# RoPE partner halves: by a permutation matmul in place of extra projection columns

### What is the reference?

```python
h = rmsnorm(x, g_pre_mix) * (1.0 + scale1) + shift1
z = h @ w_in                                  # q | k | v | lx | lg
q, k, v, lx, lg = jnp.split(z, [512, 640, 768, 1280], axis=-1)
def rot(xa, pos):                             # on each 32 of a head's 64 dims
    x1, x2 = xa[..., :16], xa[..., 16:]
    return concat([x1 * cos - x2 * sin, x2 * cos + x1 * sin])
attn = attention(rope_2d(q), rope_2d(k), v)   # windowed, with a sink
lru  = rg_lru(conv(lx)) * gelu(lg)
x = x + gate1 * rmsnorm(concat([attn, lru]) @ w_out, g_post_mix)
x = x + gate2 * rmsnorm(square(relu(h2(x) @ w_up)) @ w_down, g_post_mlp)
```

### Which lines change?

The partner columns of q and k leave the weight matrix (2560 to 1920 columns). ScalarE copies each projected chunk from PSUM to SBUF as bf16, and TensorE multiplies the copy by a 128x128 permutation matrix, loaded at the start; that product takes the place of the second projection. VectorE's work is as before. The ten chunks go through a pipeline of three stages, the latest stage first: in step k TensorE has the permutation of chunk k-2 and then the projection of chunk k, ScalarE the copy of chunk k-1.

```diff
-NEXT = 2560
+NEXT = 1920
-C_QS = 1792
-C_K = 2304
-C_KS = 2432
+C_K = 1792
...
-    wqk = carve(XA, 16384, 24576, BF16, "p (k n) -> p k n", k=8)
+    wqk = carve(XA, 16384, 14336, BF16, "p (k n) -> p k n", k=8)
...
     P.dma("pool", ident[:], ident_d, writes=[T["ident"]])
+    T["perm"] = P.tile("perm")
+    P.dma("pool", permb[:], perm_d, writes=[T["perm"]])
...
-            P.dma("pool", wqk, win_src[:, :, 1024:2560], reads=[T_gate], writes=[T["wqk"]], key=T["wqk"])
+            P.dma("pool", wqk, win_src[:, :, 1024:1920], reads=[T_gate], writes=[T["wqk"]], key=T["wqk"])
...
-    def rope_chunk(col, cols, th, outs):
+    rope_items = []
+    for th in range(2):
+        rope_items.append((C_K, th, [(kpad[0][0:64, th * 512:(th + 1) * 512], 0, 64, [T_kp[th]]),
+                                     (kpad[1][64:128, th * 512:(th + 1) * 512], 64, 128, [T_kp[th]])]))
+        for c in range(4):
+            rope_items.append((C_Q + c * 128, th, [(qT[:, c, th * 512:(th + 1) * 512], 0, 128, [T_qT[th]])]))
+    R_st = {}
+
+    def R_s0(n):
+        col, th, outs = rope_items[n]
         a, at = proj_fm(wqk, T["wqk"], col - QK0, th)
-        b, btl = proj_fm(wqk, T["wqk"], cols - QK0, th)
+        R_st[n] = dict(a=a, at=at)
+
+    def R_s1(n):
+        d = R_st[n]
+        qb, qbt = next_hb()
+        act(qb[:, 0:512], d["a"], AF.Copy, [d["at"]], [qbt])
+        d.update(qb=qb, qbt=qbt)
+
+    def R_s2(n):
+        col, th, outs = rope_items[n]
+        d = R_st[n]
+        b, btl = next_bank()
+        mm(b, permb[:], d["qb"][:, 0:512], True, True, [T["perm"], d["qbt"]], [btl])
         t1, t1t = next_stg()
-        tt("dve", t1[:, 0:512], a, ropeC[:, th * 512:(th + 1) * 512], ALU.mult, [at, T["ropeC"]], [t1t])
+        tt("dve", t1[:, 0:512], d["a"], ropeC[:, th * 512:(th + 1) * 512], ALU.mult, [d["at"], T["ropeC"]], [t1t])
         tt("dve", t1[:, 512:1024], b, ropeS[:, th * 512:(th + 1) * 512], ALU.mult, [btl, T["ropeS"]], [t1t])
         for (oap, lo, hi, tiles) in outs:
             tt("dve", oap, t1[lo:hi, 0:512], t1[lo:hi, 512:1024], ALU.add, [t1t], tiles)
...
-    for th in range(2):
-        rope_chunk(C_K, C_KS, th, [(kpad[0][0:64, th * 512:(th + 1) * 512], 0, 64, [T_kp[th]]),
-                                   (kpad[1][64:128, th * 512:(th + 1) * 512], 64, 128, [T_kp[th]])])
-        for c in range(4):
-            rope_chunk(C_Q + c * 128, C_QS + c * 128, th, [(qT[:, c, th * 512:(th + 1) * 512], 0, 128, [T_qT[th]])])
+    pipeline(len(rope_items), [R_s0, R_s1, R_s2])
```

More of the change, by code:

```diff
@@ L223, in _build_body @@
     ident_d = din("ident", [128, 128])
+    perm_d = din("perm", [128, 128])
     ropec_d = din("rope_c", [128, NT])
@@ L288, in _build_body @@
     ident = sb("identb", [128, 128], BF16)
+    permb = sb("permb", [128, 128], BF16)
     identf = sb("identf", [128, 128], F32)
@@ L1144, in _host_layout @@
         ext += list(lx_cols[c * 128:(c + 1) * 128]) + list(lg_cols[c * 128:(c + 1) * 128])
-    ext += list(kv_cols) + list(q_cols) + list(partner(q_cols)) + list(k_cols) + list(512 + partner(k_cols - 512))
+    ext += list(kv_cols) + list(q_cols) + list(k_cols)
     ext = np.array(ext)
@@ L1184, in _host_layout @@
     ident = np.eye(128, dtype=f32)
+    ff = np.arange(128)
+    perm = np.zeros((128, 128), f32)
+    perm[partner(ff), ff] = 1.0
     f = np.arange(128)
@@ L1220, in _host_layout @@
         "w_down": np.ascontiguousarray(np.asarray(inputs["mlp_w_down"][0], f32)),
-        "sinkmat": sinkmat, "ident": ident, "gatew": gatew,
+        "sinkmat": sinkmat, "ident": ident, "gatew": gatew, "perm": perm,
     }
```

### What does the profiler show before the change?

How to read it: one execution, slowest core, us unless ns; L and a number is a source line. 1 busy time by engine, 2 the same in 40 slices (tenths; PEclk the granted TensorE clock), 3 DMA queues, 4 the chain that set the end, 5 groups by cost and what they waited for, 6 DMA issues and landing times.

```text
span 718.9 us, 6919 instructions; the slowest of 8 cores (710.3 to 718.9 us)
## 1 busy us (share of the span) xinstructions
PE 513.7 (71%) x2223; PEld 234.1 (33%) x2223; DVE 283.6 (39%) x375; ACT 241.8 (34%) x409; POOL 40.2 (6%) x52
## 2 busy tenths in 40 slices
PE   0731564799878848678661971119999998999995
PEld 0100221544324424334330431004444443444442
DVE  0004433257014674775847458203434331121121
ACT  0003542401224754836642667303333330110010
POOL 3100100100000000000000000201111100000000
PEclk9999855799858968969775996559999999999999
DMA  8999899860700000000000999899999972113112
GB/s 142 162 160 216 135 192 180 117 120 1 117 0 0 1 0 1 1 0 2 0 0 9 202 217 241 172 163 121 152 136 148 160 117 69 59 58 118 59 58 88
DMA packets 50923, 70.05 MB, mean 97 GB/s; under 512 B 2836, under 2 KB 33972, under 8 KB 50888
## 3 DMA queue, kind: packets, MB, share of 16 engines
q0 software_dynamic: 41600, 46.24, 45.4%
q1 hardware_dynamic: 9288, 23.37, 9.5%
HBM read 106.38 MB, written 9.45 MB: 161 GB/s over the span
## 4 chain that ended last, share of the span: by engine, by line
PE 42%; DMA 36%; DVE 11%; issue 6%; ACT 4%; POOL 0%; DVEq 0%; ACTq 0%; POOLq 0%; SPq 0%
PE ps L264 41%; DMA XB<-w_down 23%; DMA rows<-mod_b 5%; DMA RD<-w_up 3%; DMA rows<-gvec 3%; DVE XB L279 3%; DVE XB L248 2%; DMA XB<-mod_w 2%; ACT XB L260 2%; DVE rows L248 2%; DVE STG L248 1%; ACT STG L260 1%; ACT L260 1%; DVE XB L270 1%; DVE RD L248 1%
## 5 line engine op out<-in xcount | busy, mean ns | idle before, releaser
L264 PE MATMUL ps<-RC,RD 128*128 128x512 bf16 x512 | 113.2, 385 | 25.5 <-DMA RD<-w_up 25.5
L264 PE MATMUL ps<-XB,XA 128*128 128x512 bf16 x512 | 112.4, 383 | 3.4 <-DMA XB<-w_down 3.4
L248 DVE TENSOR_TENSOR XA<-STG 128x512 bf16<-128x512 f32 x72 | 49.9, 693 | 98.0 <-ACT STG L260 97.2
L260 ACT ACTIVATE STG<-ps 128x512 f32<-128x512 f32 (+1 forms) x72 | 41.3, 573 | 113.5 <-PE ps L264 104.5
L264 PEld LDWEIGHTS ps<-RC,RD 128*128 128x128 bf16 x512 | 50.6, 99 | 87.8 <-issue 29.1
L264 PEld LDWEIGHTS ps<-XB,XA 128*128 128x128 bf16 x512 | 50.5, 99 | 65.3 <-issue 6.1
L264 PE MATMUL ps<-RC,XA 128*128 128x512 bf16 x288 | 66.2, 389 | 0.0
L264 PE MATMUL ps<-rows,ones 1*128 1x512 f32 x24 | 22.4, 1032 | 47.6 <-DVE rows L256 26.0
L248 DVE TENSOR_TENSOR rows<-ps,rows 1x512 f32<-1x512 f32 x12 | 8.1, 679 | 108.3 <-PE ps L264 47.4
L260 ACT ACTIVATE XB<-ps 128x512 bf16<-128x512 f32 (+2 forms) x64 | 35.7, 575 | 39.9 <-PE ps L264 33.6
L256 DVE SCALAR_TENSOR_TENSOR STG<-ps,stat,RF 128x1024 f32<-128x1024 f32 x8 | 10.3, 1284 | 97.8 <-ACT stat L260 97.8
(11 more groups left out here) (98 smaller groups left out, 544.2 us busy)
## 6 DMA issues: line engine op xcount, KB each, us to landing
XB<-mod_w POOLq DMA_DIRECT2D x9, 1024.0 KB, 25.4
XB<-w_down POOLq DMA_DIRECT2D x4, 2048.0 KB, 20.5
RD<-w_up POOLq DMA_DIRECT2D x16, 512.0 KB, 11.9
XB<-w_down POOLq DMA_DIRECT2D x8, 1024.0 KB, 13.3
STG<-x SPq DMA_DIRECT2D x8, 512.0 KB, 9.6
XA<-x SPq DMA_DIRECT2D x8, 512.0 KB, 10.1
x_scratch<-XA SPq DMA_DIRECT2D x8, 512.0 KB, 8.9
STG<-x_scratch SPq DMA_DIRECT2D x8, 512.0 KB, 4.0
```

The source lines that it names most:

```text
L248: return P.op(eng, lambda e: e.tensor_tensor(out=out, in0=in0, in1=in1, op=op), reads, writes)
L260: return P.op("act", lambda e: e.activation(out=out, in_=in_, func=func, scale=scale, bias=bias), reads, writes)
L264: return P.op("pe", lambda e: e.matmul(out, lhsT=lhsT, rhs=rhs, start=start, stop=stop_), reads, writes, inc=inc)
```

### How long did it take before?

| what | value |
|---|---|
| measured time, two runs | 728.91 and 783.62 us |
| profiled execution, its own time | 720.79 us |
| profiled execution, span of the slowest core (core 0) | 718.9 us |
| spans of the 8 cores | 710.3 to 718.9 us |
| busy: PE, DVE, ACT, POOL | 513.7, 283.6, 241.8, 40.2 us |
| chain that ended last: PE, DMA, DVE, issue, ACT | 42, 36, 11, 6, 4% |

### What was predicted before the run?

The prediction took TensorE to bound the kernel where the change acts, with VectorE becoming the pacer after it. Its terms, 7 + 3.5 - 1.5, about 9 us, off undisturbed times of 721 to 729, gave 716 us, range 703 to 745.

### Did it help?

Faster: a run takes 2.1% less time than it did.

The changed kernel takes 709.69 us (median of 11 runs, 705.54 to 719.27) against 727.07 us before (10 runs on the same chip). The ratio is 0.9785, 95% interval [0.9743, 0.9826]: about 15.6 of 727 us, with 2% inside the interval.

The account below looks back on a forecast made before the run.

Parts of the forecast that it names:

- within 2%: Whole kernel: time stays within 2% of before, chance 0.62, against 0.28 faster by over 2% and 0.10 slower.
- TensorE as the bound of the stage: Rotated chunks and gate: 224 gapless matmuls take 48.51 us; 80 fewer and 10 more would alone give back 15.1 us.
- The wait for the first permutation: Start of the chunks: new copies queue on ScalarE behind the last k/v copy, so TensorE idles some 5 us.
- VectorE as the pacer: Chunks and gate: VectorE's chain, about 24.5 us, sets the pace; gate projections end some 6 us after it.
- The shorter load: Weight load, 1280 of 3072 KB less: stores leave earlier and VectorE's chain starts 2 to 5 us sooner.
- The new load ahead of the first weights: Kernel start: loading the permutation matrix ahead of the first weights costs about 0.7 to 3.5 us.
- The strongest way to be slower: TensorE's idling halves its clock through the gate's 64 matmuls, about 14 us more than now, leaving some 735 us.
- 7 us for the stage: Chunks and gate, start unmoved: the end comes at about 183 instead of 189.8, 7 us saved.
- 3.5 us for the load: Term in the sum for the smaller weight load, forecast to start VectorE's chain 2 to 5 us sooner.
- a cost of 1.5 us for the new load: Term subtracted in the sum for the load ahead of the first weights, forecast at about 0.7 to 3.5 us.

### Why was the prediction right, and where its steps failed?

**The main cause.** The change made the kernel faster, 727.07 to 709.69 us, by two separate savings in one place. Taking the second projections out, with the long weight load kept, gave 720.12 us (ratio 0.988 [0.9834, 0.9926]). Shortening the load alone, with the second projections kept, gave 722.12 us (ratio 0.9933 [0.989, 0.9975]). Their product is 0.981, within the interval of the whole change, 0.9785 [0.9743, 0.9826]. The prediction, 716 us in a range of 703 to 745 and faster, held, with a gain of 9 us where 15.6 were measured; "within 2%" had the larger chance, and the measured interval straddles that bound.

**TensorE as the bound of the stage: right.** The prediction read from 224 matmuls in 48.51 us without a gap that TensorE set this stage, and that 80 of them less and 10 more would give back 15.1 us if nothing else came in between. With the k/v copies staged in slots of their own the stage shrinks from 56.8 to 43.0 us on the mean of the cores, 13.8 us: nearly all of it comes through once the copies are out of the way. In the changed kernel itself the stage is 7.1 us shorter: the rest went into the wait for the first copy and the halved clock behind it.

**The wait for the first permutation: right in kind and size.** The prediction had the new copies queue on ScalarE behind the last k/v copy, which waits for a store, and TensorE idle for some 5 us. On the mean of the eight cores TensorE stands 4.5 us there in the changed kernel (3.27 on core 4), and 5.9 us with the second projections taken out and the long load kept. In that last kernel the stage was shorter by 5.6 us, where 7 were forecast; that these are close is in part luck, since the 7 was worked out with VectorE as the pacer, which it is not.

**VectorE as the pacer: wrong.** The step that failed is "VectorE becomes the pacer; the gate's projections then get their banks only as VectorE frees them", and so would end some 6 us after it. VectorE does work longer on its ten chunks, 25.3 us from first product to last sum on core 4 (before the change 25.2 on core 0, where the prediction read about 24.5), than TensorE on its ten permutations and eight remaining projections, 19.6 us. But the gate's 13.9 us of matmuls come behind them and eight banks lie between the two engines: TensorE never waited for VectorE, and the gate's matmuls ran 13.97 us without a gap while VectorE was rotating until 168.6 us. TensorE's one other stop in the stage, 0.73 us on every core, is the wait for ScalarE's copy of the last chunk, with no projection left to fill it: the last permutation starts 0.25 us behind that copy on every core, and VectorE was done with the bank that it takes at least 0.4 us before it started.

The sum of one core closes without VectorE. From the first k/v matmul to the end of the stage it is 56.9 us before (core 0) and 49.8 after (core 4), 7.1 less, against 15.1 of work removed. Of the 8.0 between them, 3.3 are the idle time ahead of the first permutation, about 2.8 halved clock behind it (one projection 3.41 us in place of 1.73, the next 2.43, and the two permutations around them 0.38 and 0.43 in place of 0.22), 0.7 the wait for the last copy, and 1.0 is what the k/v matmuls themselves took longer in that execution (9.49 against 8.52 us); 0.2 are left over.

**The shorter load: right sign, wrong place.** The prediction let it bring VectorE's chain 2 to 5 us forward by letting stores leave sooner. VectorE did start 5.5 us sooner, but 4.1 of them come from the stage itself starting sooner, which the prediction held fixed. The bulk loads land at about 120 us in place of 125.8, and the last 2 KB row that the modulation waits for is issued 1.5 us sooner and used 2.5 us after its issue in place of 5.0 (means of eight cores). Only 1.4 us are stores that leave sooner. Those show only together with the removed projections: with the load shortened alone, the stage is as long as before (57.1 us), because TensorE runs without a gap over ScalarE's wait.

What the stores run beside is not the weight load itself but the last three modulation pieces, 1 MB each, which GpSimd issues once the bulk loads have landed. They land at 145.2 us in place of 151.9 (means of eight cores). In the changed kernel TensorE stood 1.6 to 3.3 us on the three cores where the last of them landed 11.8 to 14.5 us behind the first k/v matmul, and 5.2 to 6.2 us on the five where that took 16.5 to 22.4 us. No run held the pieces back, so that they cause the wait is not shown.

**The new load ahead of the first weights: mis-sized.** Loading the permutation matrix first was put at 0.7 to 3.5 us. The first weight load is issued 0.53 us later (2.76 in place of 2.23 us, core 4 against core 0), and the first transposition of the norm starts at 73.9 us on the mean of the cores with and without it: nothing.

**The strongest way to be slower did start.** The prediction's way to lose was that TensorE's clock drops to half in the idle time and stays there through the gate's 64 matmuls. It fell to half behind the wait (0.50 from 143.3 to 148 us), as foreseen, but from 148 us on it was 0.97, and 1.00 for the gate's 64 matmuls: it cost about 2.8 us in place of 14.

**The size.** At the end of the stage the eight cores are 11.2 us earlier on the mean, and 10.3 at the last matmul, close to the 9 of the prediction. That is in part luck, since its terms were off both ways: 7 us for the stage where the removed projections alone gave 5.6, 3.5 us for the load where it gave 4.1 at the start and 1.4 inside the stage, and a cost of 1.5 us for the new load where there was none. The timed runs gained 15.6. Part of the difference is that the profiled execution before was one of its faster ones, 720.79 us where the runs have a median of 727.07: over 23 executions its eight spans average 717.2 us, in the profiled one 714.5, while after the change it is 703.2 over 11 executions and 704.2 in the profiled one. By the averages the cores gained 14.0 us. What the other 3 us are, between the stage's 11.2 and these 14.0, no trace shows; the long stretches of attention and weight transfers behind the stage have the same work in both kernels. That stays open, and it shows with the long load kept too, where the permutation gained 8.7 us in the timed runs and 5.4 at the end of the stage.

### What carries over to other kernels?

An engine that runs without a gap can hide the waits of its neighbours. Before cutting its work, look for the waits that it hides and ask which of them the new dependency will run into: here the copy that feeds the permutation was queued behind k/v copies that waited for stores, and moving those to free slots shortened the stage by another 6.7 us, while in the kernel before the same move left it at 57.0 us (56.8 without). And a load that seems to lie in the shade can still be worth cutting when tiny transfers on the critical chain share the queues with it: 1280 KB less to load (2560 KB at the source, where a weight has four bytes) brought the stage forward by about 4 us. And the engine that a wait's line names is the one that finished last, not always the one waited for: a wait that is 0.73 us on every core, whatever VectorE is doing, was ScalarE's copy.

### What did the runs show of the hardware?

A 2 KB row took about 5 us from its issue to VectorE's use of it while bulk loads ran (4.57 to 5.69 us over eight cores before), and 1.4 to 1.5 us on five of eight cores after the change, where the bulk loads were running out (while the row was under way the DMA share was 0.14 on core 1, and 1.09 on core 0 before the change); the rows are issued by SyncE and the bulk by GpSimd. The Trainium skill says in "DMA: Bandwidth & Descriptors", section "Issuing engines are not separate DMA queues", that transfers started by different engines run on the same 16 DMA engines and interleave; the trace agrees, in that SyncE's row is slower while GpSimd's transfers run. The wait for the last row of the kernel before, core 0 (timeline):

```profile
117.59 0.22 SPq L106 DMA_DIRECT2D rows<-gvec  x1
122.16 0.68 DVE L248 TENSOR_TENSOR rows<-ps,rows 1x512 f32<-1x512 f32 x1 [10.00 <-DMA rows<-gvec]
```

and the same of the changed kernel, core 1, where the bulk loads are all but done (the line on GpSimd waited for the last transfer behind them):

```profile
118.12 0.22 SPq L106 DMA_DIRECT2D rows<-gvec  x1
119.56 0.68 DVE L247 TENSOR_TENSOR rows<-ps,rows 1x512 f32<-1x512 f32 x1 [5.08 <-DMA rows<-gvec]
119.86 0.72 POOL L106 DMA_DIRECT2D XB<-cv  x1 [39.14 <-DMA XB<-cv]
```

From issue to use the row takes 4.57 us in the first and 1.44 us in the second.

TensorE's granted clock was 1.00 from 141.3 to 176 us before the change, where it ran without a gap; after it, on core 4, 3.27 us without work were followed by 4.7 us at 0.50, the lower of its two levels (1.2 GHz), and then 0.97 on the mean of the next 14.7 us, which were busy. On core 7, which stood only 1.62 us, it stayed at 1.00. The Trainium skill has in "TensorE: Matmul & The Clock Gate", section "What's actually happening", that the throttled state is the default and activity releases it; the trace agrees in both directions.
